# Rectifying half of the choosers' scores on another engine, exponentials behind copies and counts, and bits standing singly

## The chip, the cores and the metric

The kernel runs on one core of a Trainium2 chip. The metric is the device time of one execution in microseconds (us). Engines: PE = TensorE (matrix products into PSUM banks), DVE = VectorE, ACT = ScalarE, POOL = GpSimd, SP = SyncE (which issues the transfers here). Each engine works through its own list of instructions in order, and waits on semaphores for the others.

## The reference

Two blocks on 1024 tokens of 1024 features. The first (a short convolution and a dilated attention) is not touched. The second begins with a sparse attention: a cheap indexer scores every key for every query, the best 256 keys at or before the query are kept, and an attention over a latent of 256 features runs on these alone.

```python
c_q, c_kv, k_idx, w_idx = split(h @ w_in)
q_lat = einsum('bthd,hdc->bthc', q, w_uk) * A_HEAD_DIM ** -0.5
rel   = relu(einsum('bqhd,bsd->bqhs', qb_idx, k_idx))      # 8 indexer heads of 64
score = einsum('bqh,bqhs->bqs', wb, rel)                   # weighted sum over the heads
score = where(key_pos <= q_pos, score, -inf)
_, sel = top_k(score, 256)
logits = einsum('bqhc,bqkc->bqhk', qb_lat, kv_sel) + bias[t5_bucket(dist)]
p = softmax(logits);  o_lat = einsum('bqhk,bqkc->bqhc', p, kv_sel)
```

The output projection, a feed-forward block with a convolution and a norm follow.

## The kernel before, in words

The queries are eight tiles of 128 rows; tile i sees 128(i+1) keys. Tiles 0 and 1 see no more than 256 keys and need no choice. For tiles 2 to 7 there is a *chooser*, in three kinds of work.

**Scores.** For each of eight indexer heads, PE multiplies into one PSUM bank for each 512 keys (L1472; the two banks 4 and 5 are a ring, `t_banks`, which the turned probabilities and outputs of the attention use too). ACT rectifies the bank into the SBUF buffer `relu` (L2218) and multiplies it there by the head's weight (L2229, or L2227 straight into the tile's scores for head 0). POOL adds it to the scores (L2361). The halves u = 0 and 1 of a wide tile (4 to 7) have a room of `relu` each; tiles 2 and 3 use room 0 alone, so that one head's rectification waits for the sum of the head before. `SCORE_ORDER` is 2, 3, 6, 7, 4, 5.

**Rounds** (tiles 2 to 5). DVE finds the 256 best scores of each row in 32 rounds of eight: MAX8 (L1824), then MATCH_VALUE_LOAD and MATCH_REPLACE8 (L1826). A `bound` (L1819) masks the last keys ahead of them, and a `keep_top` (L1830) ends them.

**Bits** (tiles 6 and 7, `HALVED`). The threshold is found by 31 steps of halving, after a `row_sign` (L1838 to L1848): ACT counts the scores beyond the trial threshold (`count`, a Sign with an accumulator, L2235), and DVE sets the next bit from the count (`bit`, L1855 and L1857). A `cut_top` (L1868 to L1899) ends them. Count and bit of one tile form a chain through both engines.

The order of all this is one list, written by the plan's function `latent`. Around the chooser's steps it lays, in turn: the last projection of the queries into the latent (`lat_q` 0 to 7, L1264, whose weights are loaded and split on the way: ACT L1983, POOL L2311), the key products (`k_mul`, 16 steps, PE L1434, ACT copies them out at L2168), the value products (`v_mul`, 16 steps, PE L1446, ACT L2172), and the 64 iterations s of the attention, one for each tile and head in the order of tiles 0, 1, 2, 3, 4, 6, 7, 5. After each `lat_q`, `k_mul` and `v_mul` step a call of `choose` lays up to two or one score steps and then takes steps off the chooser's queue until their guessed cost has caught up with the allowance. In the attention the rest of the queue is spread over the iterations ahead of tile 7's last head. The queue holds the rounds of `ROUNDS_AHEAD`, then the bits of tiles 6 and 7 with the rounds of `ROUNDS_BESIDE` spread among them, the two `cut_top`, and the rounds of `ROUNDS_BEHIND`. A step of a tile first forces out the tile's outstanding scores (`score_up_to`; for tile 6 or 7, those of both), since `row_sign` and the counts write over the buffer that holds the indexer's queries.

Before, the queue has tile 3's rounds ahead of all bits, and a tile's count directly ahead of its bit, tile 6's pair behind tile 7's.

One iteration s of the attention: PE's `logits(s+1)` (L1482); `w_weigh(s)` on DVE (add the mask and the position's bias, find the maximum: L1913, L1917, L1920, L1923; `near_t` is prepared by POOL at L2376); ACT's exponential with its sum (L2241), laid at the same place as `w_weigh(s)`; the chooser's steps; PE's `values(s-3)` (L1502); every fourth iteration the copies of the finished outputs (ACT L2258), their turning (PE L1511) and copying out (ACT L2265); and `turn(s-2)`, the transposition of the probabilities (PE L1492) with its copy on ACT (L2250). So on ACT the exponential of iteration s stands ahead of the iteration's counts and copies, and waits for DVE's maximum.

Of the kernel before, what the change touches and what calls it, by code (L numbers as in the profile page):

```python
# [56 lines left out]

ROUNDS_AHEAD, ROUNDS_BESIDE, ROUNDS_BEHIND = (2, 3), (4,), (5,)
SCORE_ROOM = {2: 0, 3: 1, 4: 2, 6: 3, 7: 4, 5: 0}
# [63 lines left out]
def last_step(i):  # L123
    return HEADS * ORDER.index(i) + HEADS - 1


def relu_before(i, u):

    before = [t for t in SCORE_ORDER[:SCORE_ORDER.index(i)] if P * (t + 1) > u * HALF]
    return before[-1] if before else None  # L130

# [212 lines left out]
class Plan:  # L344
# [420 lines left out]
    def latent(self):  # L765
# [43 lines left out]
        def score(i, hh):  # L809
            rooms = [self.take(t_banks, "relu", i, hh, u) for u in range(-(-P * (i + 1) // HALF))]  # L810
            self.add("score", i, hh, rooms)
# [9 lines left out]
        def bits(i):  # L821

            makes = [[(i, 0.3, lambda: self.add("bound", i)), (i, 1.6, lambda: self.add("row_sign", i))]]
            for j in range(BITS - 1, -1, -1):
                makes.append([(i, 0.0, lambda j=j: self.add("count", i, j))])
                makes.append([(i, 0.4, lambda j=j: self.add("bit", i, j))])
            return makes

# [89 lines left out]
        for s in range(n_s + 4):  # L918
            if s < n_s:
                if s + 1 < n_s:  # L920
                    logits(s + 1)
                if s % HEADS == 0:
                    finish_choice(s)
                self.add("w_weigh", s, l_rooms[s])
                while score_steps and s >= (last_step(room_before(score_steps[0][0])) if room_before(score_steps[0][0]) is not None else 0):
                    score_steps.pop(0)[1]()
                    break
                choose(rate * lasts[s], 0)
            if s % 4 == 0 and 4 <= s <= n_s:
                self.add("w_inverse", s // 4 - 1)  # L930
            if 3 <= s < n_s + 3:
                values(s - 3)
                if s % 4 == 2:
                    self.add("y_out", s // 4 - 1, y_room[0])
            if s >= 4 and s % 4 == 3:
                turn_y((s - 4) // 4)
            if 2 <= s < n_s + 2:
                turn(s - 2)

        self.add("leave_attention")  # L940
# [50 lines left out]
def build(nc, ins, out):  # L991
    ctx = ExitStack()
    with ctx:
# [183 lines left out]
        def refuse_of(refuse, i):  # L1177
            return refuse[:, :, 0:P * (i + 1) // refuse.shape[1]]

        def parts_of(i, n):  # L1180
# [341 lines left out]
        def vector(e, q):  # L1522
            for kind, *a in steps:
# [282 lines left out]
                elif kind == "split_turned":  # L1806
                    n, t, _, rooms = a
                    for u, room in enumerate(rooms):
                        q.wait_ge(*at("w_hi_t", n, u))
                        e.tensor_tensor(w_lo[:, t, 4 * u:4 * u + 4, :], blocks_of(room), w_hi[:, t, 4 * u:4 * u + 4, :].bitcast(F32),  # L1810
                                        ALU.subtract).then_inc(*(up("w_lo_t", n) if u else up("w_lo_t", n, u)))
                elif kind == "enter_late":
                    q.wait_ge(*at("in_causal"))
                    e.memset(causal[:, 0:P], 0.0).then_inc(*up("causal_edge"))
                elif kind == "bound":
                    i, = a
# [155 lines left out]
        def scalar(e, q):  # L1972
            for kind, *a in steps:
# [231 lines left out]
                elif kind == "score":  # L2205
                    i, hh, rooms = a
                    n = P * (i + 1)
                    for u, room in enumerate(rooms):
                        a0, z0 = u * HALF, min((u + 1) * HALF, n)
                        r, wcol = relu[:, u, 0:z0 - a0], w_idx[:, i, hh:hh + 1]  # L2210
                        if hh > 1:
                            q.wait_ge(*at("score_sum", i, hh - 1, u))
                        elif hh == 1:
                            q.wait_ge(*at("relu_w", i, 0, u))
                        elif relu_before(i, u) is not None:
                            q.wait_ge(*at("score_sum", relu_before(i, u), IDX_HEADS - 1, u))
                        q.wait_ge(*at("score", i, hh, u))
                        e.activation(r, bank_of(room)[:, 0:z0 - a0], ACT.Relu).then_inc(*up("relu", i, hh, u))  # L2218
                        q.wait_ge(*at("relu", i, hh, u))
                        if hh == 0:  # L2220
# [6 lines left out]
                            e.activation(scores_of(i)[:, a0:z0], r, ACT.Copy, scale=wcol).then_inc(*up("relu_w", i, hh, u))  # L2227
                        else:
                            e.activation(r, r, ACT.Copy, scale=wcol).then_inc(*up("relu_w", i, hh, u))  # L2229
                elif kind == "count":  # L2230
# [5 lines left out]
                                 bias=cut_bits[:, c:c + 1].bitcast(F32), scale=cut[:, c, 1:2], accum_out=cut[:, c, 0:1]).then_inc(*up("count", i, j))  # L2236
                elif kind == "w_weigh":
                    s, room = a
                    row, st = w_prob[:, s % RING, 0:P * (tile_of(s) + 1)], w_stat[:, s % RING, :]
# [65 lines left out]
        def gpsimd(e, q):  # L2305
            for kind, *a in steps:
# [44 lines left out]
                elif kind == "score":  # L2351
                    i, hh, rooms = a
                    n = P * (i + 1)
                    if hh:
                        for u in range(len(rooms)):
                            a0, z0 = u * HALF, min((u + 1) * HALF, n)
                            o = scores_of(i)[:, a0:z0]
                            q.wait_ge(*at("relu_w", i, hh, u))
                            if hh > 1:
                                q.wait_ge(*at("score_sum", i, hh - 1, u))  # L2360
                            e.tensor_tensor(o, o, relu[:, u, 0:z0 - a0], ALU.add).then_inc(*up("score_sum", i, hh, u))  # L2361
                elif kind == "w_weigh":
# [183 lines left out]
```

## Time and profile before

| | us |
|---|---|
| median of 3 runs | 3106.21 (3103.26 to 3109.88) |
| the profiled execution | 3105.43 |
| its span, first to last instruction | 3103.6 |
| lat_q stage, from its first product at | 1784.9 |
| k_mul stage, from | 1845.7 |
| v_mul stage, from | 1896.5 |
| attention: logits of tile 0, 1, 2, 3, 4 from | 1929.7, 1951.0, 1973.5, 2007.3, 2058.4 |
| weighing of tile 4's first head on DVE | 2071.0 |

The mean granted TensorE clock of the span is 0.954 of full speed. A row of a view of windows gives the window and its length, then for PE, PEld (weight loads), DVE, ACT and POOL the busy time with the number of instructions, then the granted clock (1.00 is 2.4 GHz, 0.50 is 1.2 GHz), DMA's share and GB/s. A row of a timeline gives start, duration, engine, line and operation, and in brackets how long the engine was idle before it and what it waited for.

### The profile page before, as it was taken

To read this page: it belongs to the slowest core of one execution; us is meant where nothing else is said; L and a number is where in the kernel's file an instruction comes from. 1 tells how busy PE (TensorE), PEld (TensorE's weight loads), DVE (VectorE), ACT (ScalarE), POOL (GpSimd) and SP (SyncE) were. 2 spreads that over 40 slices of the span, in tenths; PEclk is the share of its full clock that TensorE was granted. 3 is DMA by queue.
4 is the path that set the end of the run, shared out by engine and by line. 5 is a ranking of instruction groups with operands and counts; after the bars stand their busy time and mean duration, and the time that the engine had idled before them with its cause. 6 is when DMAs were issued, how large, how long until landed. Compare 5 with 4: busy or idle time off the path is not lost. (4 is left out here: it accounts for less than half of the span.)

```text
span 3103.6 us, 33800 instructions
## 1 busy us (share of the span) xinstructions
PE 2827.3 (91%) x13053; PEld 2273.3 (73%) x13053; DVE 1403.5 (45%) x2702; ACT 1143.6 (37%) x2155; POOL 991.0 (32%) x669
## 2 busy tenths in 40 slices
PE   5999998699999999999989997677898999999998
PEld 4777877488788888887867644445686888888886
DVE  5443445446446364464445268659534212212224
ACT  5111112343444444434434478864514212112122
POOL 2222232344334344343322354121233323223231
PEclk8999999799999999999989998779999999999998
DMA  5332232232222222222221210000111111111111
GB/s 199 88 86 76 77 88 68 99 83 63 62 56 69 56 62 63 56 67 58 56 76 34 76 56 21 1 1 1 62 41 41 41 55 48 44 52 43 52 42 67
DMA packets 302778, 185.23 MB, mean 60 GB/s; under 512 B 11742, under 2 KB 296986, under 8 KB 301338
## 3 DMA queue, kind: packets, MB, share of 16 engines
q1 hardware_dynamic: 301466, 178.88, 19.7%
q10 hardware_dynamic: 1152, 4.19, 0.4%
q8 instruction: 103, 1.69, 0.2%
q14 instruction: 57, 0.47, 0.0%
HBM read 169.77 MB, written 13.28 MB: 59 GB/s over the span
## 5 line engine op out<-in xcount | busy, mean ns | idle before, releaser
L1264 PE MATMUL psum<-h_hi_t,w_hi_t 128*128 128x512 f32 x2576 | 1046.8, 406 | 74.9 <-POOL w_lo_t L2311 46.1
L1264 PE MATMUL psum<-h_hi_t,w_lo_t 128*128 128x512 f32 x2576 | 1015.8, 394 | 0.0
L1264 PE MATMUL psum<-h_lo_t,w_hi_t 128*128 128x512 f32 x2576 | 1015.3, 394 | 0.0
L2311 POOL TENSOR_TENSOR w_lo_t<-w_raw_t,w_hi_t 128x1024 fp32r<-128x1024 f32 (+4 forms) x223 | 484.0, 2170 | 1619.1 <-ACT w_hi_t L1983 1619.1
L1264 PEld LDWEIGHTS psum<-h_hi_t,w_hi_t 128*128 128x128 f32 x2576 | 491.4, 191 | 188.3 <-issue 54.8
L1264 PEld LDWEIGHTS psum<-h_hi_t,w_lo_t 128*128 128x128 f32 x2576 | 490.5, 190 | 106.9
L1264 PEld LDWEIGHTS psum<-h_lo_t,w_hi_t 128*128 128x128 f32 x2576 | 491.7, 191 | 97.6 <-issue 0.5
L1983 ACT ACTIVATE w_hi_t<-w_raw_t 128x1024 fp32r<-128x1024 f32 (+4 forms) x223 | 211.5, 949 | 522.3 <-DMA w_raw_t<-in_conv_w_in 242.4
L1646 DVE SCALAR_TENSOR_TENSOR x_t<-psum,mod_t,x_t 128x512 f32<-128x512 f32 x128 | 95.9, 750 | 305.5 <-PE psum L1264 305.4
L2099 ACT ACTIVATE prob_t<-prob_t,stat_t 128x256 f32<-128x256 f32 (+2 forms) x192 | 88.2, 460 | 240.6 <-DVE stat_t L1728 240.6
L1693 DVE TENSOR_TENSOR rot_t<-psum,cos_t 128x512 f32<-128x512 f32 x96 | 66.1, 689 | 210.6 <-PE psum L1264 192.6
L1264 PE MATMUL psum<-f_hi_t,w_hi_t 128*128 128x512 f32 x352 | 136.9, 389 | 0.0
L1264 PE MATMUL psum<-f_lo_t,w_hi_t 128*128 128x512 f32 x352 | 136.9, 389 | 0.0
L1264 PE MATMUL psum<-f_hi_t,w_lo_t 128*128 128x512 f32 x352 | 136.9, 389 | 0.0
L1502 PEld LDWEIGHTS psum<-v_tok_l_t,w_prob_t_t 128*128 128x128 f32 x576 | 76.3, 205 | 69.6 <-ACT w_prob_t_t L2250 63.6
L1502 PE MATMUL psum<-v_tok_l_t,w_prob_t_t 128*128 128x128 f32 x576 | 87.0, 300 | 43.2 <-ACT w_prob_t_t L2250 42.9
L1482 PE MATMUL psum<-x_t,q_t 128*128 128x512 f32 (+3 forms) x192 | 85.8, 562 | 40.3 <-DVE w_stat_t L1917 21.7
L1947 DVE TENSOR_SCALAR f_cv_t<-u_pad_t,par_b_t 128x1024 f32<-128x1024 f32 x22 | 16.6, 753 | 233.2 <-ACT u_pad_t L2285 233.2
L2080 ACT ACTIVATE swp_t<-psum 64x512 f32<-64x512 f32 x96 | 57.1, 595 | 163.3 <-DVE rot_t L1693 162.8
L1768 DVE TENSOR_SCALAR prob_t<-prob_t,share_t 128x256 f32<-128x256 f32 (+2 forms) x192 | 117.1, 662 | 0.0
L1699 DVE TENSOR_TENSOR swp_t<-swp_t,sin_t 128x512 f32<-128x512 f32 x96 | 69.7, 726 | 102.3 <-ACT swp_t L2081 102.0
L1704 DVE TENSOR_TENSOR qk_t<-rot_t,swp_t 128x512 f32<-128x512 f32 x96 | 113.4, 1182 | 3.3
(257 smaller groups left out, 3957.2 us busy)
## 6 DMA issues: line engine op xcount, KB each, us to landing
w_raw_t<-in_dil_w_in SPq DMA_DIRECT2D x64, 512.0 KB, 4.3
w_raw_t<-in_ada_w SPq DMA_DIRECT2D x48, 512.0 KB, 5.6
w_raw_t<-in_f_w_in SPq DMA_DIRECT2D x44, 512.0 KB, 3.8
w_raw_t<-in_conv_w_in SPq DMA_DIRECT2D x32, 512.0 KB, 4.5
w_raw_t<-in_w_mod SPq DMA_DIRECT2D x32, 512.0 KB, 5.5
w_first_t<-in_w_mod SPq DMA_DIRECT2D x8, 1024.0 KB, 14.0
x_park<-x_t SPq DMA_DIRECT2D x2, 4096.0 KB, 11.9
x_t<-x_park SPq DMA_DIRECT2D x16, 512.0 KB, 6.1
```

Source lines behind the costliest of these rows:

```text
L1264: done = e.matmul(bank_of(room), wp[:, s, k, :], ap[:, k, half_of(h)], start=(k == 0 and i == 0), stop=(k == kt - 1 and i == 2))
L1482: done = e.matmul(bank_of(room)[:, a0:z0], q_all[:, hd, i * P:(i + 1) * P], k_all[:, hd, a0:z0], start=True, stop=True)
L1502: done = e.matmul(blocks_of(room)[:, s % 4, :], w_prob_t[:, s % 2, j, :], v_tok_l[:, j, hd * P:(hd + 1) * P], start=(j == 0), stop=(j == i))
L1646: e.scalar_tensor_tensor(out=x[:, d, half_of(h)], in0=bank_of(room), scalar=mod[:, gate_col:gate_col + 1], in1=x[:, d, half_of(h)], op0=AL ...
L1693: e.tensor_tensor(rot[:, b % 2, :], bank_of(room), cos[:, half_of(h)], ALU.mult).then_inc(*up("rope_cos", gi, j, h))
L1699: e.tensor_tensor(sines, sines, sin[:, half_of(h)], ALU.mult).then_inc(*up("rope_sin", gi, j, h))
L1704: e.tensor_tensor(to, cosines.rearrange("p (i c) -> p i c", c=r), sines.rearrange("p (i c) -> p i c", c=r), ALU.add).then_inc(*up("qk", gi ...
L1768: e.tensor_scalar(row, row, share[:, g, t:t + 1], None, ALU.mult).then_inc(*up("p", hd, j))
L1983: e.activation(w_hi[:, s, 0:kt, :], w_raw[:, n % RAW, 0:kt, :], ACT.Copy).then_inc(*up("w_hi", n))
L2080: e.activation(to[0:DH // 2, :], bank_of(room)[DH // 2:DH, :], ACT.Copy).then_inc(*up("rope_swap", gi, j, h, 0))
L2099: e.activation(row, row, ACT.Exp, bias=stat[:, hd % 2, 2, c:c + 1], scale=D_SCALE, accum_out=stat[:, hd % 2, 1, c:c + 1]).then_inc(*up("p_ ...
L2311: e.tensor_tensor(w_lo[:, s, 0:kt, :], w_raw[:, n % RAW, 0:kt, :], w_hi[:, s, 0:kt, :].bitcast(F32), ALU.subtract).then_inc(*up("w_lo", n))
```

## The change

It has four parts.

1. **Rectification.** Of a wide tile's score (more than 512 keys, tiles 4 to 7) the second half, and of tiles 2 and 3 the odd heads, are rectified and weighted by DVE, in one `tensor_scalar` from PSUM (maximum with 0, times the weight) into room 1 of `relu` (for head 0 into the scores). ACT keeps room 0, with two instructions as before. The bank is given back by whichever engine read it. `rectified_before` says whose sum a room's next use waits for. The DVE instructions stand in DVE's list where the score step stands in the plan. POOL's sums stay.
2. **Exponentials.** `w_exp(s)` is a step of its own at the end of iteration s: on ACT it stands behind the iteration's counts, output copies and the copies of `turn(s-2)`.
3. **Bits.** A tile's next count is laid directly behind the bit that it needs, and the units of tiles 6 and 7 alternate singly, with the spare rounds between them.
4. **Rounds.** Tile 3's rounds move from ahead of the bits to among them.

By the plan, the first count then stands at the fourth key product instead of the eighth value product, and all of tile 7's scores that are still open are forced out there. Up to the first logits the new order lays 36 counts (before 16); 26 are left for the attention (before 46), and 29 rounds of tile 4 (before 24). From the first weighing of tile 4 on, the order of the steps is the same in both, but for the place of `w_exp`.

```diff
-ROUNDS_AHEAD, ROUNDS_BESIDE, ROUNDS_BEHIND = (2, 3), (4,), (5,)
+ROUNDS_AHEAD, ROUNDS_BESIDE, ROUNDS_BEHIND = (2,), (3, 4), (5,)
...
-def relu_before(i, u):
...
+def half_room(i, hh, u):
+
+    return u if P * (i + 1) > HALF else hh % 2
+
+
+def rectified_before():
+
+    before, last = {}, [None, None]
+    for i in SCORE_ORDER:
+        for hh in range(IDX_HEADS):
+            for u in range(-(-P * (i + 1) // HALF)):
+                r = half_room(i, hh, u)
+                if r == 0 or hh:
+                    before[i, hh, u], last[r] = last[r], (i, hh, u)
+    return before
...
-            rooms = [self.take(t_banks, "relu", i, hh, u) for u in range(-(-P * (i + 1) // HALF))]
+            rooms = [self.take(t_banks, "relu_v" if half_room(i, hh, u) else "relu", i, hh, u) for u in range(-(-P * (i + 1) // HALF))]
...
-            makes = [[(i, 0.3, lambda: self.add("bound", i)), (i, 1.6, lambda: self.add("row_sign", i))]]
+            makes = [[(i, 0.3, lambda: self.add("bound", i)), (i, 1.6, lambda: self.add("row_sign", i)),
+                      (i, 0.0, lambda: self.add("count", i, BITS - 1))]]
             for j in range(BITS - 1, -1, -1):
-                makes.append([(i, 0.0, lambda j=j: self.add("count", i, j))])
                 makes.append([(i, 0.4, lambda j=j: self.add("bit", i, j))])
+                if j:
+                    makes[-1].append((i, 0.0, lambda j=j: self.add("count", i, j - 1)))
...
                 turn(s - 2)
+            if s < n_s:
+                self.add("w_exp", s)
...
+                elif kind == "score":
+                    i, hh, rooms = a
+                    n = P * (i + 1)
+                    for u, room in enumerate(rooms):
+                        if not half_room(i, hh, u):
+                            continue
...
+                        to = relu[:, 1, 0:z0 - a0]
+                        if hh == 0:
+                            to = scores_of(i)[:, a0:z0]
...
+                        q.wait_ge(*at("score", i, hh, u))
+                        e.tensor_scalar(to, bank_of(room)[:, 0:z0 - a0], 0.0, w_idx[:, i, hh:hh + 1], ALU.max, ALU.mult).then_inc(
+                            *up("relu_v", i, hh, u))
...
                     for u, room in enumerate(rooms):
+                        if half_room(i, hh, u):
+                            continue
...
-                elif kind == "w_weigh":
-                    s, room = a
+                elif kind == "w_exp":
+                    s, = a
...
-                            e.tensor_tensor(o, o, relu[:, u, 0:z0 - a0], ALU.add).then_inc(*up("score_sum", i, hh, u))
+                            e.tensor_tensor(o, o, relu[:, half_room(i, hh, u), 0:z0 - a0], ALU.add).then_inc(*up("score_sum", i, hh, u))
```

## Rows read from the trace of the kernel before

**Rows 1.** The page: busy time, share and instructions of each engine.
```profile
PE 2827.3 (91%) x13053; PEld 2273.3 (73%) x13053; DVE 1403.5 (45%) x2702; ACT 1143.6 (37%) x2155; POOL 991.0 (32%) x669
```

**Rows 2.** Windows: key products, value products, the gap, and two stretches behind.
```profile
1845.70:1896.50 50.80, 50.80 (x164) 27.45 (x161) 47.13 (x100) 44.53 (x83) 32.31 (x30) 1.00 0.07 21
1896.50:1919.10 22.60, 22.34 (x97) 17.85 (x96) 19.88 (x58) 18.09 (x32) 7.52 (x7) 1.00 0.14 39
1919.10:1929.70 10.60, 0.01 (x1) 0.01 (x1) 7.69 (x26) 10.60 (x20) 0.00 (x0) 0.74 0.06 17
...
2071.00:2107.00 36.00, 20.29 (x99) 15.36 (x100) 27.11 (x67) 10.77 (x27) 4.94 (x7) 0.76 0.00 0
2107.00:2192.00 85.00, 70.32 (x425) 51.17 (x424) 82.27 (x182) 38.53 (x84) 11.80 (x16) 1.00 0.00 1
```

**Rows 3.** Windows: attention of tiles 0, 1, 2 and 3, and to tile 4's weighing.
```profile
1929.69:1950.97 21.28, 9.19 (x30) 6.73 (x30) 13.87 (x53) 15.02 (x36) 3.44 (x7) 0.50 0.00 1
1950.97:1973.45 22.48, 15.37 (x62) 10.78 (x62) 16.70 (x59) 19.41 (x53) 5.78 (x8) 0.69 0.00 0
1973.45:2007.33 33.88, 17.07 (x87) 11.52 (x86) 23.10 (x88) 26.55 (x62) 5.85 (x9) 0.93 0.00 1
2007.33:2058.43 51.10, 43.00 (x142) 22.84 (x142) 24.12 (x89) 42.72 (x90) 15.82 (x18) 0.78 0.00 0
2058.43:2071.04 12.61, 7.63 (x38) 5.65 (x36) 6.47 (x22) 10.11 (x22) 3.48 (x5) 0.86 0.00 1
```

**Rows 4.** Waits in 1929.7 to 2071: us in total, times, longest us.
```profile
DVE cut_off_t L1855 <- ACT q_idx_t L2235: 38.5, 22, 5.2
...
PE psum L1502 <- ACT w_prob_t_t L2250: 31.4, 17, 3.6
...
ACT w_prob_t L2241 <- DVE w_stat_t L1920: 13.4, 11, 2.1
```

**Rows 5.** Timeline: one head of tile 2's scores.
```profile
1776.08 0.49 ACT L2218 ACTIVATE relu_t<-psum 128x384 f32<-128x384 f32 x1 [1.10 <-POOL work_t L2361]
1776.60 0.61 ACT L2229 ACTIVATE relu_t<-relu_t,w_idx_t 128x384 f32<-128x384 f32 x1
...
1777.29 0.99 POOL L2361 TENSOR_TENSOR work_t<-work_t,relu_t 128x384 f32<-128x384 f32 x1 [1.25 <-ACT relu_t L2229]
```

**Rows 6.** Timeline of PE: the position bias and lat_q 4.
```profile
1793.68 0.48 PE L1414 MATMUL psum<-x_t,rel_t 32*8 32x384 f32 x1 [4.49 <-DMA x_t<-in_bucket_hot]
...
1815.36 0.77 PE L1264 MATMUL psum<-cq_hi_t,w_hi_t 128*128 128x512 f32 x1 [1.76 <-POOL w_lo_t L2311]
```

**Rows 7.** Groups of DVE by line and form, 1771.7 to 1929.7.
```profile
L1855 DVE TENSOR_SCALAR cut_off_t<-cut_t 128x1 int32<-128x1 f32 x14 | 3.0, 211 | 4.3 <-ACT q_idx_t L2235 4.2
...
L1810 DVE TENSOR_TENSOR w_lo_t<-psum,w_hi_t 128x512 fp32r<-128x512 f32 x4 | 2.6, 686 | 22.6 <-ACT w_hi_t L2160 22.6
...
L1830 DVE TENSOR_SCALAR work_t<-work_t 128x384 f32<-128x384 f32 x1 | 0.8, 837 | 0.0
...
L1830 DVE TENSOR_SCALAR work_t<-work_t 128x512 f32<-128x512 f32 x1 | 0.4, 427 | 0.0
```

**Rows 8.** Timeline of DVE: two rounds of tile 3 begin, one round apart.
```profile
1859.40 0.69 DVE L1824 MAX8 top_t<-work_t 128x8 f32<-128x512 f32 x1
...
1860.91 0.69 DVE L1824 MAX8 top_t<-work_t 128x8 f32<-128x512 f32 x1
```

**Rows 9.** Timeline of ACT at the end of the value products.
```profile
1917.77 1.13 ACT L2235 ACTIVATE q_idx_t<-keep_t,cut_bits_t,cut_t 128x896 bf16<-128x896 f32 x1
...
1918.88 1.23 ACT L2235 ACTIVATE q_idx_t<-keep_t,cut_bits_t,cut_t 128x1024 bf16<-128x1024 f32 x1
...
1920.11 0.58 ACT L2172 ACTIVATE v_tok_l_t<-psum 128x512 f32<-128x512 f32 x1
```

**Rows 10.** Windows: the granted clock in two stretches of the attention.
```profile
1980.00:1985.00 5.00, 2.65 (x16) 1.86 (x16) 4.59 (x18) 4.50 (x10) 1.46 (x2) 1.00 0.00 0
...
2015.00:2035.00 20.00, 19.16 (x46) 10.54 (x46) 10.82 (x37) 15.09 (x32) 6.38 (x7) 0.53 0.00 0
```

More of the change, by code:

```diff
@@ L124, in last_step @@
     return HEADS * ORDER.index(i) + HEADS - 1
-def relu_before(i, u):
-    before = [t for t in SCORE_ORDER[:SCORE_ORDER.index(i)] if P * (t + 1) > u * HALF]
-    return before[-1] if before else None
+def half_room(i, hh, u):
[9 more added lines that the diff above has]
+    return before
 def room_before(i):
@@ L1178, in refuse_of, with rectified, added_up @@
             return refuse[:, :, 0:P * (i + 1) // refuse.shape[1]]
+        room_taken = rectified_before()
+        def rectified(i, hh, u):
+            return ("relu_v" if half_room(i, hh, u) else "relu_w"), i, hh, u
+        def added_up(i, hh, u):
+            return ("score_sum", i, hh, u) if hh else rectified(i, hh, u)
         def parts_of(i, n):
@@ L1812, in vector @@
                 elif kind == "enter_late":
+                    q.wait_ge(*at("token_sum", "c", 0, 1))
                     q.wait_ge(*at("in_causal"))
                     e.memset(causal[:, 0:P], 0.0).then_inc(*up("causal_edge"))
+                elif kind == "score":
[4 more added lines that the diff above has]
+                            continue
+                        a0, z0 = u * HALF, min((u + 1) * HALF, n)
+                        to = relu[:, 1, 0:z0 - a0]
+                        if hh == 0:
+                            to = scores_of(i)[:, a0:z0]
+                            if SCORE_ROOM[i] > 1:
+                                q.wait_ge(*at("spread", "c", 1, 1))
+                            if room_before(i) is not None:
+                                q.wait_ge(*at("weighed", last_step(room_before(i))))
+                                q.wait_ge(*at("near", last_step(room_before(i))))
+                        elif room_taken[i, hh, u]:
+                            q.wait_ge(*at(*added_up(*room_taken[i, hh, u])))
+                        q.wait_ge(*at("w_idx"))
+                        q.wait_ge(*at("score", i, hh, u))
+                        e.tensor_scalar(to, bank_of(room)[:, 0:z0 - a0], 0.0, w_idx[:, i, hh:hh + 1], ALU.max, ALU.mult).then_inc(
+                            *up("relu_v", i, hh, u))
                 elif kind == "bound":
@@ L2208, in scalar @@
                     for u, room in enumerate(rooms):
+                        if half_room(i, hh, u):
+                            continue
                         a0, z0 = u * HALF, min((u + 1) * HALF, n)
[L2210 to L2216, printed above, removed]
+                        r, wcol = relu[:, 0, 0:z0 - a0], w_idx[:, i, hh:hh + 1]
+                        if room_taken[i, hh, u]:
+                            q.wait_ge(*at(*added_up(*room_taken[i, hh, u])))
                         q.wait_ge(*at("score", i, hh, u))
@@ L2226, in scalar @@
                                 q.wait_ge(*at("near", last_step(room_before(i))))
-                            e.activation(scores_of(i)[:, a0:z0], r, ACT.Copy, scale=wcol).then_inc(*up("relu_w", i, hh, u))
-                        else:
-                            e.activation(r, r, ACT.Copy, scale=wcol).then_inc(*up("relu_w", i, hh, u))
+                            r = scores_of(i)[:, a0:z0]
+                        e.activation(r, relu[:, 0, 0:z0 - a0], ACT.Copy, scale=wcol).then_inc(*up("relu_w", i, hh, u))
                 elif kind == "count":
@@ L2357, in gpsimd @@
                             o = scores_of(i)[:, a0:z0]
-                            q.wait_ge(*at("relu_w", i, hh, u))
-                            if hh > 1:
-                                q.wait_ge(*at("score_sum", i, hh - 1, u))
-                            e.tensor_tensor(o, o, relu[:, u, 0:z0 - a0], ALU.add).then_inc(*up("score_sum", i, hh, u))
+                            q.wait_ge(*at(*rectified(i, hh, u)))
+                            q.wait_ge(*at(*added_up(i, hh - 1, u)))
+                            e.tensor_tensor(o, o, relu[:, half_room(i, hh, u), 0:z0 - a0], ALU.add).then_inc(*up("score_sum", i, hh, u))
                 elif kind == "w_weigh":
```

## The prediction

> **What bounds the kernel now.** I read the page first, then the windows of the stages that the diff touches, then the waits in them, then single instructions. On the page PE is busy for 91% of the span [rows 1]; that average hides the stretch that matters. The windows by stage show it. In the key products PE is busy for all of 50.8 us, and in the value products for 22.3 of 22.6 us: PE is the bound there, and work on other engines is free as long as it keeps up [rows 2]. Then PE stands still for 10.6 us, while ACT is busy throughout: the copies of the last values stand behind counts [rows 2, 9]. From the first logits to the weighing of tile 4 (141.4 us) nobody is full. ACT is the busiest, at 15.0 of 21.3, 19.4 of 22.5, 26.6 of 33.9 and 42.7 of 51.1 us [rows 3], except for tile 3, where PE's 43.0 us, much of it at half clock, lie level with ACT's. The waits say how ACT holds the others [rows 4]: DVE's bits wait 38.5 us for counts, PE's values wait 31.4 us for turned probabilities that ACT copies behind counts, and ACT itself waits 13.4 us for DVE's maximum before an exponential. Behind 2071 DVE has the two `cut_top` and tile 5's rounds (27.1 of 36.0, 82.3 of 85.0 us) [rows 2].
>
> **The sum**, against the profiled 3105.4 us (1.8 us of it outside the span, 0.8 us under the median; I give the result at the median, 3106.2).
>
> *Price of the rectification.* No row shows a one-input DVE instruction from PSUM of this width. The nearest are a two-input one from PSUM, 0.69 us for 512, and one-input ones from SBUF, 0.43 for 512 and once 0.84 for 384 [rows 7]. I take the PSUM row, 0.69, as it reads the same memory, and by its width 0.55 for 384, 0.45 for 256, 0.3 for 128, keeping 0.43 and 0.84 as ends. DVE then gets 4 x 0.55 (tile 2), 4 x 0.69 (tile 3), 8 x 0.55 (6), 8 x 0.69 (7), 8 x 0.3 (4) and 8 x 0.45 (5): 21 us, with ends of 13 and 34. ACT loses 0.49 + 0.61 for each 384 [rows 5], by width 1.3 for 512, 0.87 for 256, 0.65 for 128: 41 us. Neither is time by itself; what counts is where they lie.
>
> *Tile 2's scores and lat_q.* Before lat_q the heads go round a chain: rectify 0.49, weight 0.61, sum 0.99, then the next [rows 5], some 2.24 us a head, 17.8 for eight. With a second room two heads share one round: ACT's 1.10 and DVE's 0.55 lie beside each other, and POOL's two sums (1.98) fit into 2.25. Seven us go, between 4 (if POOL's queue sets the pace) and 8. They reach PE, since SP issues the transfer that PE's bias rows wait 4.49 us for behind a split that POOL does after these sums. Later the wait of 1.76 for POOL's split [rows 6], and some 1 us at half clock behind it, go as tile 3's rectifications also pair. I take 10 us (6 to 11): key products from 1835.7. The rectifications of tiles 3 and 6 stand in DVE's list ahead of three or four rounds each and beside PE's products; I cost them at nothing there. Without that cover they are 10 us.
>
> *Forced scores.* Three heads of tile 7 go beside products at PE's pace (50.8 / 16, or some 3.3 us each), then five in a row, with no product between. POOL's two sums (1.3 each, from 0.99 by width [rows 5]) and ACT's next rectification, which waits for one of them, give 2.65 us a head. 3 x 3.3 + 5 x 2.65 = 23 us, and 1.5 for the row sign: the first count runs at 1860.
>
> *From there to the first logits.* Counts take 1.11 and 1.23, mean 1.17, a copy 0.48, from start to start [rows 9]; a round of tile 3 takes 1.51 [rows 8], of tile 4 by width 1.7; a bit is two operations of 0.21 [rows 7], 0.42. Eight key steps with tile 4's scores: ACT 8 x (0.48 + 1.25) + 10 x 1.17 = 25.5, DVE 9 x 1.51 + 8 x 0.42 + 8 x 0.3 + 2 = 21.4, PE 23: I take 28. Five more: DVE 7 x 1.51 + 6 x 0.42 = 13.1, more than ACT's 9: 13.5. Value products: DVE 16 x 1.51 + 3 x 1.7 + 21 x 0.42 + 0.7 = 38.8, ACT 16 x 0.48 + 20 x 1.17 = 31, PE 22.3: 40. In all 81.5 us, so logits(0) at 1941.5, 12 later than the 1929.7 of before. Ends: 76 (DVE's 73 nearly full, 1936) and 95 (a fifth lost to turns between the two engines, 1955). Queued behind each waiting bit on DVE are the next rounds and rectifications, and behind those PE's bank; queued behind each waiting count on ACT are the copies of keys and values, and PE's product banks behind those. POOL has 18 of 50.8 us free here [rows 2], and no transfer is moved.
>
> *Attention.* 26 counts remain of 46, 20 x 1.17 = 23 us less on ACT, and 7 us less of tile 5's rectification. DVE loses 20 bits (8.4) and gains five rounds (8.5) and 3.6 of rectification. So DVE becomes the busier engine: some 14.2, 16.1, 23.0 and 28 us in the four tiles, against ACT's 11.5, 14.7, 20.7 and 27.5 [rows 3]. ACT, the busiest before, filled 0.71 to 0.86 of the time. With the exponential moved behind the counts, ACT no longer waits for the maximum ahead of work that is ready, so I take 0.83 to 0.88 for DVE: 17, 18.5 and 26 us for tiles 0 to 2 (before 21.3, 22.5, 33.9). Tile 3 stays with PE, at 42 (before 51.1). The stretch to the weighing loses two counts, 11 (before 12.6). Sum 114.5 instead of 141.4, 27 less; ends 100 and 130 (fill of 0.95 with PE at full clock, or of 0.7).
>
> *Exponentials.* Their own part is in that fill. What is late next: exp(s) now ends an iteration later, but its turn on PE stands two iterations behind. That hides it; without that cover 0.7 us an iteration would show. Behind 2071 the order is the same and DVE is the bound [rows 2]: nothing. The stages after it only shift.
>
> Weighing of tile 4 at 1941.5 + 114.5 = 2056 instead of 2071: 15 us less, **3091**.
>
> **The rivals.**
>
> *B, tile 3 at full clock.* From 2015 to 2035 PE is 96% busy at a granted 0.53, close to 1.2 GHz, while at 1980 it is granted 1.00 with 2.65 of 5 us busy [rows 10]. What PE did before was to wait and to run short products, and the 10.6 us of standstill had brought 0.50 to tile 0 [rows 2, 3]. If the standstill and the waits for copies go, the products of tiles 0 and 3 run at 2.4 GHz: PE's 43.0 at a mean of 0.78 become some 34, tile 3 takes 37 instead of 42, and tiles 0 to 2 lose 5 more with a DVE fill of 0.95. 1940 + 104 = 2044: 3079. Against it: the 20 us at half clock came with PE all but full, so something besides idleness holds the clock down. The Trainium skill's "TensorE: Matmul & The Clock Gate", section "What's actually happening", has it that an idle stretch brings the half clock and sustained work the full one. By that rule tile 3 would run at full clock and the sum would come out with B; the 20 us here run against it, so B stays behind my forecast.
>
> *C, moved and not saved.* If the bit and count chains and the rounds between them take turns rather than overlap, the stretch of the products takes 95 us and eats what the attention gains: logits(0) at 1955, weighing at 2069.5: 3105. For it: DVE and ACT have 73 and 66 us to do there, PE only 52 (73.1 less three products and tile 7's heads), so the bound that PE gave is gone. Against it: with two tiles' chains in flight ACT was full before [rows 2, 9].
>
> *D, slower: PE starved of banks.* One of the two score banks is now given back by DVE, whose list is in order, so a rectification can stand behind a round (1.51) and a bit that waits for a count. PE then waits within each key step. If that brings its clock to half, as the gap did in tile 0 [rows 3], its 52 us become up to 104, some 95, and the five forced heads add 5: logits(0) near 1966, weighing at 2081 with the same attention, 3116. It decides once the stretch from the first count to the logits lasts over 96 us, where the gain of 15 is gone. Against it: the full clock at 53% busy [rows 10], and that tile 4's halves on DVE are short. The dear end of the price, 0.84, pushes the same way by at most 13 us.
>
> *The change does less than it says* is part of C: in the forced run and in tile 2 POOL's sums, which stay, may set the pace however quick the rectification is.
>
> **How the numbers follow.** Forecast 0.47, B 0.20, C 0.17, D 0.16. The predicted time is the forecast's. 0.2%, about what a measurement of this kernel can tell from no change, is 6.2 us. Faster: nearly all of the forecast, and B: 0.64. Same: C and a little of the forecast's tail: 0.20. Slower: D, 0.16. The early logits (1936) with the attention's short end (100) give 2036, 35 us less: 3071. The late logits (1955) with a long attention (123) give 2078, 7 more: 3113. These hold C and the near part of D, and leave out some 0.1 of D and a little beyond B. The forecast's own range, 3080 to 3100, is the same sum with half of these ends.
>
> **What would show it.** Right: the waits of POOL's sums on ACT in tile 2's scores halve and key products start near 1836; DVE rectifications of 512 near 0.69; the first count near 1860; logits(0) near 1942, with DVE over 85% busy in the value products; the wait of ACT's exponential for the maximum nearly gone; weighing of tile 4 near 2056; later stages of equal length. Wrong: PE's clock under 1.00 in the key products (D); logits(0) beyond 1950 (C); tile 3 in under 38 us at a clock over 0.9 (B); or a stage behind 2071 that changes its length, for which this sum has no term.

## The result and the profile after

The changed kernel takes 3074.4 us (median of 4, 3073.7 to 3080.3) against 3105.8: a ratio of 0.9899, with a 95% interval of 0.9887 to 0.9911, or 31 us less. The forecast was 15 less; the direction and the range held, the size did not. The profiled execution is the longest of the four (3080.3); it begins its first score 2.1 us later than the profiled one of before (1773.8 against 1771.7), and what follows the attention takes 861.3 us in it against 859.1; over all traces of this case that part takes 858.9 to 863.5. So stages are compared by their lengths.

The windows of the changed kernel, in order: lat_q, key products, value products up to the first logits, then from there to the weighing of the first head of tiles 1, 2, 3 and 4 (columns as in [rows 2, 3]). The last four are cut at weighings on DVE; [rows 3] and the prediction cut a tile at its first logits on PE, so single tiles of the two can't be compared.

```profile
1781.93:1838.10 56.17, 52.53 (x171) 29.68 (x171) 36.13 (x86) 31.45 (x56) 29.49 (x30) 0.93 0.23 68
1838.10:1898.60 60.50, 57.46 (x162) 30.60 (x161) 45.25 (x114) 41.85 (x70) 33.80 (x31) 0.86 0.06 18
1898.60:1943.96 45.36, 26.20 (x98) 18.19 (x96) 43.63 (x123) 40.88 (x71) 5.61 (x4) 0.88 0.08 23
1943.96:1960.47 16.51, 11.79 (x40) 9.04 (x40) 14.74 (x53) 13.82 (x37) 4.18 (x8) 0.51 0.00 1
1960.47:1980.45 19.98, 14.10 (x66) 9.93 (x64) 17.71 (x57) 16.22 (x47) 5.79 (x8) 0.83 0.00 1
1980.45:2005.20 24.75, 17.86 (x94) 10.96 (x92) 22.96 (x82) 20.59 (x51) 5.09 (x7) 1.00 0.00 1
2005.20:2044.58 39.38, 32.80 (x157) 19.54 (x156) 32.12 (x102) 32.84 (x69) 19.34 (x23) 1.00 0.00 1
```

Key products begin 64.3 us behind the first score (before 74.0). They and the value products are longer than before (60.5 and 45.4 against 50.8 and 33.2 [rows 2]), and PE is no longer full in them. From the first logits to tile 4's weighing it takes 100.6 us instead of 141.4 [rows 3], with DVE busy for 0.89, 0.89, 0.93 and 0.82 of the four windows. Behind that weighing the rest of the attention keeps its length to within 1 us (172.6 against 173.5).

The waits of ACT from the first logits to tile 4's weighing, in the changed kernel. No wait of an exponential is among them; the counts wait for bits now.

```profile
ACT q_idx_t L2280 <- DVE cut_bits_t L1905: 10.4, 13, 1.5
ACT w_prob_t_t L2295 <- PE psum L1517: 2.8, 3, 1.6
```

The same view of the kernel before has, beside the 13.4 us of [rows 4], a second row of the exponential's, for the narrow tiles, which the prediction left out:

```profile
ACT w_prob_t L2241 <- DVE w_stat_t L1923: 7.2, 8, 2.5
```

The groups of DVE's new rectification (times in us and ns), by width:

```profile
L1861 DVE TENSOR_SCALAR relu_t<-psum,w_idx_t 128x512 f32<-128x512 f32 x11 | 8.2, 746 | 19.6 <-PE psum L1497 17.7 <-POOL keep_t L2405 1.9
L1861 DVE TENSOR_SCALAR relu_t<-psum,w_idx_t 128x384 f32<-128x384 f32 x11 | 6.8, 614 | 20.4 <-PE psum L1497 11.3 <-POOL keep_t L2405 5.5 <-POOL work_t L2405 3.6
L1861 DVE TENSOR_SCALAR relu_t<-psum,w_idx_t 128x256 f32<-128x256 f32 x7 | 3.3, 478 | 1.1 <-PE psum L1497 1.0
L1861 DVE TENSOR_SCALAR relu_t<-psum,w_idx_t 128x128 f32<-128x128 f32 x7 | 2.4, 348 | 3.3 <-POOL keep_t L2405 3.1 <-PE psum L1497 0.2
```

ACT's timeline in the forced scores and at the first count, and PE's at the first logits, of the changed kernel:

```profile
1851.83 0.60 ACT L2264 ACTIVATE relu_t<-psum 128x512 f32<-128x512 f32 x1 [1.38 <-POOL keep_t L2405]
...
1854.56 0.60 ACT L2264 ACTIVATE relu_t<-psum 128x512 f32<-128x512 f32 x1 [1.37 <-POOL keep_t L2405]
...
1860.19 0.60 ACT L2264 ACTIVATE relu_t<-psum 128x512 f32<-128x512 f32 x1 [1.47 <-PE psum L1497]
...
1867.85 0.60 ACT L2216 ACTIVATE x_t<-psum 128x512 f32<-128x512 f32 x1 [3.49 <-PE psum L1459]
1869.13 0.60 ACT L2264 ACTIVATE relu_t<-psum 128x512 f32<-128x512 f32 x1 [0.69 <-PE psum L1497]
...
1870.39 1.12 ACT L2280 ACTIVATE q_idx_t<-keep_t,cut_bits_t,cut_t 128x896 bf16<-128x896 f32 x1
...
1943.96 1.22 PE L1507 MATMUL psum<-x_t,q_t 128*128 128x128 f32 x4 [12.33 <-ACT v_tok_l_t L2220]
```

The first forced heads take 2.73 us and wait for POOL's sum; the last three take 2.82 and wait for PE, whose score products then take 0.79 us each where the first took 0.50. PE stands still for 12.3 us ahead of the first logits, longer than before, behind copies of values on ACT. In the window of the value products DVE is busy for 43.6 of 45.4 us.

### The profile page after: what moved, and what is told of

The parts are those of the page before. It is cut to its first block, busy times and chain, and to the rows that moved or that the text cites. A ratio compares the mean times of both kernels' runs of the same rounds, so it can differ in the third digit from the quotient of the medians.

```text
span 3078.5 us, 33756 instructions
## 1 busy us (share of the span) xinstructions
PE 2826.4 (92%) x13053; PEld 2274.7 (74%) x13053; DVE 1421.9 (46%) x2742; ACT 1107.7 (36%) x2075; POOL 991.5 (32%) x669
## 4 chain that ended last, share of the span: by engine, by line
PE 76%; DVE 11%; issue 3%; POOL 3%; ACT 3%; DMA 2%; SPq 1%; DVEq 0%; POOLq 0%; ACTq 0%
PE psum L1289 64%; PE psum L1405 3%; PE psum L1354 2%; DVE top_t L1872 2%; DVE work_t L1874 2%; DMA w_raw_t<-in_conv_w_in 1%; POOL w_lo_t L2356 1%; PE psum L1383 1%; PE psum L1527 1%; DVE w_raw_t L1589 1%; PE psum L1422 1%; PE psum L1497 1%; PE psum L1344 1%; DVE w_raw_t L1586 1%; SPq L2455 1%
## 5 line engine op out<-in xcount | busy, mean ns | idle before, releaser
L2367 POOL TENSOR_TENSOR w_raw_t<-w_raw_t 128x512 f32<-128x512 f32 x96 | 105.6, 1100 | 7.5
L1405 PEld LDWEIGHTS psum<-prob_t_t,v_tok_t 128*128 128x128 f32 (+1 forms) x768 | 97.8, 191 | 9.8 <-issue 2.8
```

The lines of the kernel that those rows point to most:

```text
L1405: done = e.matmul(to, v_tok[g][0:n, ch, :], prob_t[0:n, j % 2, s, q0:q0 + n_q], start=(s == 0 and j in (0, 2)), stop=(j == BUNDLES - 1 and ...
L2367: e.tensor_tensor(block[:, 0:k, :], block[:, 0:k, :], block[:, k:2 * k, :], ALU.add).then_inc(*up("mod_tree_g", c, k))
```

## The experiments

Four parts make few independent ones; I call them **R** (rectification), **E** (exponentials) and **B** (bits and rounds). All eight combinations of the three were run. Ratios are to the kernel before, timed on the same chip; gains are the ratio's part of 3105.8 us. The stage lengths are worked out from the starts of the first score, of the first key, value and logits products, of tile 4's first weighing and of the output product in each trace. R alone is not clear of noise: its interval reaches 1.

| parts | ratio (95%) | gain | to key products | key products | to first logits | to tile 4's weighing | to output |
|---|---|---|---|---|---|---|---|
| none | 1 | 0 | 74.0 | 50.8 | 33.2 | 141.4 | 173.5 |
| R | 0.9991 (0.9982 to 1.0) | 3 | 64.3 | 52.0 | 42.0 | 138.2 | 173.6 |
| E | 0.9924 (0.9907 to 0.994) | 24 | 75.3 | 50.8 | 33.2 | 121.4 | 171.4 |
| B | 0.9973 (0.9963 to 0.9982) | 8 | 75.5 | 64.2 | 41.5 | 110.5 | 173.4 |
| R, E | 0.9914 (0.9897 to 0.993) | 27 | 63.8 | 52.1 | 42.0 | 116.7 | 171.2 |
| R, B | 0.995 (0.9935 to 0.9965) | 16 | 64.4 | 60.1 | 45.4 | 111.2 | 173.3 |
| E, B | 0.9962 (0.9949 to 0.9975) | 12 | 73.9 | 65.9 | 41.5 | 104.3 | 171.7 |
| R, E, B: the change | 0.9899 (0.9887 to 0.9911) | 31 | 64.3 | 60.5 | 45.4 | 100.6 | 172.6 |

**Exponentials alone (E).**

```diff
+            if s < n_s:
+                self.add("w_exp", s)
...
-                elif kind == "w_weigh":
-                    s, room = a
+                elif kind == "w_exp":
+                    s, = a
```

> The kernel before, with the exponentials alone moved to the end of their iteration. Theory F (the gain beyond the forecast comes from ACT no longer standing in wait for DVE's maximum with ready work behind it): the stretch from the first logits to the weighing of tile 4 falls from 141 to 120 to 130 us, the time to 3086 to 3096. Rival L (the 20 fewer counts and the halved rectification alone make the attention shorter; the place of the exponential is worth nothing): under 3 us, 3103 or more.

3082.5 us, 3.5 under F's range: a step moved by two added lines and a changed name gives three quarters of the whole gain. The windows of the attention, as above for tiles 0 to 3:

```profile
1929.60:1951.78 22.18, 11.57 (x39) 8.93 (x40) 16.11 (x62) 18.25 (x45) 4.17 (x8) 0.50 0.01 1
1951.78:1974.04 22.26, 14.24 (x66) 9.82 (x64) 17.86 (x64) 20.87 (x56) 5.82 (x8) 0.82 0.00 0
1974.04:2001.68 27.64, 18.09 (x93) 11.30 (x94) 22.28 (x86) 26.96 (x65) 5.09 (x7) 1.00 0.01 1
2001.68:2051.02 49.34, 37.35 (x156) 22.53 (x155) 27.90 (x103) 46.47 (x98) 19.34 (x23) 0.90 0.00 1
```

and its row of ACT's waits for the maximum, where before there were two of 13.4 and 7.2:

```profile
ACT w_prob_t L2243 <- DVE w_stat_t L1925: 1.1, 1, 1.1
```

ACT does the same work as before, and fills 0.94 to 0.98 of tiles 1 to 3. Of its 20.6 us of waits 19.5 are gone, and the stretch is 20.0 shorter. Theory F stands and L falls. The rest of the attention is 2 us shorter too (171.4 instead of 173.5), where the forecast had nothing.

**The change without the exponentials (R, B).** The first hunk of E taken out of the changed kernel again, the step's name back to `w_weigh`.

> The changed kernel with the exponentials back where w_weigh stands. F: the stretch from the first logits to the weighing of tile 4 grows from 101 to 110 to 120 us, the time to 3083 to 3093. L: within 3 us of the changed kernel's 3074.

3091.8 us and 111.2 in the attention, both as F said. The waits of the exponentials are back, in full, though 20 counts fewer stand in ACT's list:

```profile
ACT w_prob_t L2284 <- DVE w_stat_t L1966: 17.5, 14, 2.4
ACT w_prob_t L2284 <- DVE w_stat_t L1969: 5.6, 11, 0.8
```

**Rectification alone (R).** Old rounds, bits and exponentials with the diff's `half_room` and its users.

> The kernel before with VectorE's rectification alone (old rounds, old bits, old place of the exponentials). Both theories: key products 10 us earlier, first logits 9 to 11 earlier, tile 3 of the attention some 5 us shorter as ACT loses 7 us of tile 5's scores; 3089 to 3096. If VectorE's list held PSUM banks (the slower rival of the prediction), the key products would take over 54 us and the time would be over 3100.

A miss: 3102.7. Key products come 9.7 us earlier, as expected, but the first logits stand where they were, 158.3 us behind the first score. The windows of the key products and of the value products up to the logits:

```profile
1839.15:1891.18 52.03, 51.15 (x163) 27.34 (x162) 49.44 (x110) 31.40 (x51) 32.17 (x29) 1.00 0.07 21
1891.18:1933.14 41.96, 23.95 (x98) 18.68 (x97) 35.73 (x99) 28.34 (x49) 7.49 (x7) 0.82 0.08 25
```

PE's key products have the full clock and are held by DVE for 0.9 us only. DVE is all but full in the key products (49.4 of 52.0 us, before 47.1 of 50.8 [rows 2]) with tile 3's rounds still ahead of the bits. In the value products (ACT's timeline, then PE's waits) the first count waits for them, the value copies stand behind that count, and PE behind the copies:

```profile
1910.81 1.13 ACT L2276 ACTIVATE q_idx_t<-keep_t,cut_bits_t,cut_t 128x896 bf16<-128x896 f32 x1 [7.80 <-DVE cut_bits_t L1892]
```

```profile
PE psum L1467 <- ACT v_tok_l_t L2216: 7.5, 1, 7.5
```

So the gain of lat_q comes out as a wait one stage later.

**All but the rectification (E, B).** The three other parts on the kernel before.

> The changed kernel with all rectification back on ACT (new rounds, bits and exponentials). Tile 2's scores and lat_q lose their 10 us, and ACT has 8 x 1.3 more in tile 7's forced scores and 5 in tile 4's: 3084 to 3094. If the half clock in tile 3 (before) came from the standstill and the waits ahead of it and not from the scores' load, tile 3 keeps a clock over 0.9 here; if it came with ACT's rectification of tile 5's scores, the clock there falls under 0.85 again.

3093.8, at the upper end of what was expected, and 12 us slower than E alone by the ratios. The key products with the forced scores:

```profile
1845.16:1911.05 65.89, 63.55 (x163) 33.92 (x162) 33.80 (x97) 59.00 (x108) 34.20 (x32) 0.77 0.06 17
```

ACT is the fullest of the helpers there (59.0 of 65.9), and PE's clock is 0.77. Tile 3's clock was 0.91, just over the 0.9 of the first reading, by which the half clock did not come with ACT's rectification of tile 5's scores. The standstill ahead of tile 0 was 12.3 us here, longer than before, so it alone did not bring that half clock either; that the waits did is not shown.

**Bits and rounds alone (B).**

```diff
-ROUNDS_AHEAD, ROUNDS_BESIDE, ROUNDS_BEHIND = (2, 3), (4,), (5,)
+ROUNDS_AHEAD, ROUNDS_BESIDE, ROUNDS_BEHIND = (2,), (3, 4), (5,)
```

with the diff's `bits`.

> The kernel before with the new rounds and bits alone. If the moved counts gain in the attention by themselves, as the forecast had it (27 us there, 12 to 23 lost ahead of it, since all rectification stays on ACT): 3100 to 3106, with first logits near 181 and the stretch to tile 4's weighing at 112 to 120 us. If they gain nothing without the rectification, because ACT has lost in the forced scores what it saves later: 3106 to 3115.

3098.8, a little under the first reading. The attention's stretch is 30.9 us shorter, the first logits 23.1 later. So the moved counts gain what the forecast said of them, and more (27 us there). They overlap with E: with E in place B takes 17 us off the stretch, not 31, and without R the loss ahead of it is larger than that.

**Rectification and exponentials (R, E).** The changed kernel with old rounds and old bits.

> The rectification and the exponentials' place together, with the old rounds and old bits. If the moved counts are needed for the gain (the forecast's reading: 23 us less on ACT in the attention): first logits 158 us behind the first score as in the kernel before, the attention to tile 4's weighing over 115 us, 3080 to 3085. If the place of the exponential has taken ACT's waits and the rectification the load of tile 3, the moved counts only shift work from the attention into the value products: attention 108 to 113, 3073 to 3079, level with the changed kernel.

3080.3, by all three signs the first reading: the attention takes 116.7 us. Tile 3, where ACT loses tile 5's second halves, falls from 49.3 to 44.5, with ACT still the fullest; the first logits stay at 158. B is worth the remaining 5 us by the ratios, whose intervals overlap.

**The exponentials' place in all four pairs.** Four pairs of kernels differ in E alone. The waits of ACT for the maximum from the first logits to tile 4's weighing, without E, are 20.6 us with neither R nor B, 23.2 with R, 17.1 with B, and 23.1 with both. The rows of R and then of B:

```profile
ACT w_prob_t L2282 <- DVE w_stat_t L1964: 16.0, 12, 2.3
ACT w_prob_t L2282 <- DVE w_stat_t L1967: 7.2, 8, 2.5
...
ACT w_prob_t L2243 <- DVE w_stat_t L1922: 11.5, 13, 1.9
ACT w_prob_t L2243 <- DVE w_stat_t L1925: 5.6, 11, 0.8
```

By the table E shortens that stretch by 20.0, 21.5, 6.2 and 10.6 us. So the rows give the price with the old rounds, and only a third to a half of it comes with the new ones. There ACT's counts wait for DVE's bits instead: 10.4 us in the change, as shown above, and 7.2 in E, B:

```profile
ACT q_idx_t L2239 <- DVE cut_bits_t L1861: 7.2, 11, 0.9
```

**Bits or rounds.** The changed kernel with one half of B undone. `old_bits` restores the pairing of count and bit:

> The changed kernel with the old pairing of count and bit, and tile 3's rounds among the bits. If singly standing bits matter by themselves, ACT's waits for bits in the value products and DVE's waits for counts grow by over 8 us: 3080 or more. If only the place of the rounds matters: 3072 to 3077.

3075.7 (0.9898, 0.9883 to 0.9912), the same as the change within the noise: that bits stand singly shows no gain by itself, though it moves time between stages (the key products take 64.2 us instead of 60.5, the attention 95.7 instead of 100.6). `old_rounds` restores the order of tile 3's rounds:

> The changed kernel with tile 3's rounds ahead of all bits again, so that the counts begin in the value products and tile 7's scores stand one by one beside the key products. If the moved counts are needed: first logits near 160, attention over 112, 3078 to 3084. If they only shift work: 3072 to 3077, with key products of 52 us instead of 60.

3085.6 (0.9926, 0.9912 to 0.9941), just over the first reading's range: slower than with both new, and by the median slower than with both old (R, E), whose interval overlaps its own. The key products were 51.8 us, as expected of mere shifting, but the logits came at 160.5 and the attention took 120.5. Of the two halves it is the place of the rounds that the change needs.

**The clock of tile 3.** In the kernel before:

```diff
-                    for a0 in range(0, n, HALF):
+                    for a0 in [a0 for a0 in range(0, n, HALF) for _ in range(2 if 12 <= s < 25 else 1)]:
```

> The kernel before, with each logits product of iterations 12 to 24 (end of tile 1, tile 2, first of tile 3) made twice into the same bank; the second one writes the same numbers. PE is busy for 17 of 34 us there, so the copies lie in its idle time. If the half clock in tile 3 (2015 to 2035) is a cause of its length, tile 3 then runs at a clock over 0.95 and its weighings take under 50 us instead of 55: 3097 to 3101. If it only goes along with ACT's waits and load: 3104 to 3108, whatever the clock.

3109.1 (1.0004, 0.9995 to 1.0014), 1 us over the second reading's range, with the kernel before at 3107.5 beside it. Windows of tile 2 and tile 3 with the doubled products:

```profile
1979.70:2015.21 35.51, 24.26 (x108) 15.34 (x108) 22.38 (x87) 27.83 (x64) 5.09 (x7) 0.95 0.00 1
2015.21:2070.41 55.20, 40.96 (x156) 24.47 (x155) 27.86 (x102) 45.71 (x95) 19.30 (x23) 0.85 0.00 1
```

The clock rose less than I had hoped, from 0.78 to 0.85, and took 3.2 us off PE's 44.2 in that window; the window took 55.2 us as before. In as far as the clock could be moved, tile 3's length did not follow it. What a clock of 1.00 there would give the kernel before was not reached, so that part stays open.

**Filling VectorE's idle time.** The change leaves DVE idle for 20 of the 56.2 us of lat_q, and full ahead of the logits. First try:

```diff
-            choose(3.2, 2)
+            choose(4.4, 2)
...
+        queue, spare = queue + spare[:12], spare[12:]
```

> A try for a faster version: the changed kernel with an allowance of 4.4 instead of 3.2 for each lat_q, and twelve of tile 3's rounds ahead of the bits. VectorE is busy for 36 of 56 us in lat_q and for 18 of 25 in the forced scores, and full while PE stands still for 12 us ahead of the first logits. If it is VectorE's rounds that set the first logits, they come 6 to 12 us earlier and the time is 3062 to 3069. If its in-order list then holds score banks in lat_q, that stage grows by over 4 us and the time stays at 3072 to 3078.

3085.3: the second case in its mechanism, but over 7 us beyond its range. Lat_q, and PE's waits for DVE in it:

```profile
1779.97:1845.43 65.46, 57.58 (x172) 32.62 (x171) 46.23 (x111) 30.56 (x54) 28.86 (x28) 0.84 0.20 59
```

```profile
PE psum L1498 <- DVE relu_t L1862: 2.7, 1, 2.7
PE psum L1498 <- DVE keep_t L1862: 2.1, 1, 2.1
```

DVE did 10 us more there, and lat_q took 9.3 more: the rectifications behind the rounds held PE's score banks for 4.8 us, and the clock was 0.84 (0.93 in the change). That is the mechanism of rival D, but not in the change's own order. Two things were altered at once here, the allowance and the twelve rounds; which of them costs what is not shown.

Then three others. `part8` is `old_bits` with eight of tile 3's rounds ahead of the bits and the old allowance:

```diff
         spare = [step for i in ROUNDS_BESIDE for step in rounds(i)]
+        queue, spare = queue + spare[:8], spare[8:]
```

> The changed kernel with the old pairing of count and bit (3075.7) and eight of tile 3's rounds ahead of the bits. VectorE is idle for 7 of 25 us in the forced scores: if the rounds fill that, first logits 4 to 6 us earlier, 3069 to 3073. If the later begin of the counts costs as much: 3074 to 3080.

`mix` is R and E with tiles 7 and 4 left to ACT, in two rooms; `mix16` has `old_bits` with sixteen rounds ahead and the same tiles left to ACT.

```diff
+def on_vector(i, hh, u):
+
+    return half_room(i, hh, u) and i not in (7, 4)
```

> Rectification and exponentials with the old rounds and bits (3080), but tiles 7 and 4 rectified by ACT alone in their two rooms. In that kernel VectorE's rounds set the first logits while ACT is busy for 31 of 52 us in the key products. If so, taking 8 us off VectorE there brings the first logits to 148 to 152 us behind the first score instead of 158, and 3071 to 3075. If ACT's counts set them: 3079 to 3082.

> Both: sixteen of tile 3's rounds ahead of the bits, tiles 7 and 4 rectified by ACT alone. With fewer forced scores in a row and 8 us off VectorE: 3064 to 3071. If ACT's rectifications stand in the way of counts and copies, as with all of them on ACT (key products 66 us): 3078 or more.

`mix` takes 3073.9 (0.9886, 0.9872 to 0.9901): the first logits come at 150.5 instead of 157.8, as expected if VectorE sets them. So the time of the change can be had without B. `mix16` takes 3073.9 too, between its two ranges; ACT is full in its value products (42.4 of 43.0 us). `part8` takes 3068.7, just under its first range. Key products and value products of its base `old_bits`, then its own key products, value products and tile 1:

```profile
1838.17:1902.39 64.22, 59.06 (x163) 31.26 (x162) 43.86 (x114) 41.33 (x70) 34.12 (x31) 0.84 0.06 17
1902.39:1947.26 44.87, 26.97 (x98) 19.57 (x96) 42.97 (x121) 40.18 (x70) 5.61 (x4) 0.82 0.08 24
...
1836.96:1889.67 52.71, 52.09 (x162) 28.28 (x161) 47.04 (x119) 37.78 (x62) 32.00 (x29) 0.98 0.07 21
1889.67:1931.64 41.97, 25.00 (x98) 18.32 (x96) 38.89 (x110) 39.68 (x71) 7.34 (x6) 0.87 0.09 25
...
1948.68:1967.37 18.69, 11.69 (x66) 7.74 (x64) 17.25 (x59) 16.96 (x49) 5.80 (x8) 1.00 0.00 1
```

With eight rounds ahead, seven of tile 7's eight scores stand beside key products again: these take 52.7 us instead of 64.2 (60.5 in the change), at a clock of 0.98, and the logits come 14 us earlier than in `old_bits` (11 than in the change), not 4 to 6. The attention takes 100.0 us, 4 more than in `old_bits` and as long as in the change. Timed again beside the changed kernel, and with bits standing singly:

> The same kernel as part8, timed again beside the changed kernel: 3067 to 3070.

> The changed kernel itself, timed again: 3073 to 3076, 4 to 7 us over part8_again.

> Eight rounds of tile 3 ahead, with bits standing singly as in the changed kernel. If the pairing does not matter (as between the changed kernel and the one with old pairing, 3074.4 and 3075.7): 3067 to 3070. If it matters where the lists are full: over 3072 or under 3065.

3067.1 (3065.6 to 3070.0) against 3074.1 (3073.3 to 3075.3) for the change: the fastest version, 7 us under it and 38 under the kernel before (0.9876, 0.9861 to 0.9891). With single bits it takes 3070.1, at the edge of the range for no difference; its ratio lies within the interval of the paired one's.

## Why the prediction was right in direction and wrong in size

**Tile 2 and lat_q: right.** 10 us forecast, 9.7 measured: 5.1 ahead of lat_q's first product and 4.6 in it, where the wait of the bias rows fell from 4.5 [rows 6] to 1.4. The rectification costs 0.75, 0.61, 0.48 and 0.35 where I took 0.69, 0.55, 0.45 and 0.3, about a tenth more, and PE's waits for it in lat_q are 0.8 us.

**Up to the first logits: right in sum.** 12 us later forecast, 12.2 measured. Inside, two errors cancelled, which is luck. The first count came at 1870.4, or 1868 by the first score, and not at 1860. The five forced heads are not where it was lost: from the fourth head's rectification to the row sign they took 13.9 us, and 13.25 were reckoned. But the fourth head began 13.7 us behind the first key product instead of 9.9, the row sign took 2.0 instead of 1.5, and behind it 2.6 us more went by, as the count stands in ACT's list behind the copy of the fourth key product and tile 4's first head. From the first count on it took 73.6 us, not 81.5; the two chains did overlap with the rounds, so C is out.

**The attention: wrong.** 27 us forecast, 40.7 measured. The step that failed is the one on the exponentials: "their own part is in that fill". I let their place raise a fill from 0.71 to 0.86 of ACT to 0.83 to 0.88 of DVE. Without them the change takes 111.2 us there, close to my 114.5, and 3091.8 in all, where I had said 3091; in the sum the forecast is that of the change without part 2. By tile that nearness is partly luck: cut at logits, as in the prediction, the kernel without part 2 takes 13.6, 21.1, 24.2, 44.8 and 7.5 us where I had 17, 18.5, 26, 42 and 11. The change takes 13.0, 20.4, 21.8, 37.0 and 8.4. Their part is 10.6 us of the attention and 16 of the time on top of the rest, and 20 and 24 alone. The profile had the price in two rows. ACT was the busiest engine, and a wait in its own list was idle time of the bound: 13.4 and 7.2, together 20.6 us. I quoted one of the rows, took it as an efficiency, and missed the other. Their sum is the price only where ACT stays the bound: without part 2 the changed kernel has DVE busier than ACT in all four windows (33.7 against 31.8 us in tile 3's), and there 23.1 us of rows gave 10.6.

**Rival B came nearest in time (3079), and its sign for tile 3 came.** Cut at logits, as B had it, tile 3 took 37.0 us at a clock of 1.00 (before 51.1 at 0.78 [rows 3]), where B said 37:

```profile
1999.16:2036.16 37.00, 32.04 (x143) 17.73 (x142) 29.79 (x96) 33.14 (x69) 16.30 (x20) 1.00 0.00 1
```

"Tile 3 stays with PE, at 42" was wrong, then: PE is busy for 32.0 of these 37.0 us, less than ACT. But B's premise did not come: the standstill ahead of tile 0 grew from 10.6 to 12.3 us, and tile 0 ran at 0.51. Three things speak against the clock as the cause of the gain. `warm` moved it, as far as it did, without moving the time. Cut at weighings, tile 3 took 41.6, 44.5, 46.3, 47.2 and 49.3 us in the combinations whose clock there lies between 0.90 and 0.93 (in this order: E, B; R, E; R, B; B alone; E alone), and 45.6 in `old_rounds` at 0.80. And E alone took 4.2 us off tile 0 (17.1 instead of 21.3, cut at logits) at a clock of 0.50 in both. What stays open is how much of tile 3 belongs to the clock: 7.8 of the 10.6 us that part 2 gives in the change lie there (37.0 instead of 44.8), and the clock went from 0.92 to 1.00. The rule of the Trainium skill that stood beside B ("TensorE: Matmul & The Clock Gate", "What's actually happening") would have sustained work bring the full clock; the 20 us at 0.53 with PE 96% busy [rows 10] are not explained by it, nor by a run here.

**D's sign came, but not its mechanism.** PE's clock in the key products was 0.86. It was low in the forced scores and just behind them, and full from the first count to the end of the key products, where D had put the trouble:

```profile
1847.00:1872.00 25.00, 24.17 (x49) 9.77 (x47) 14.06 (x36) 11.94 (x20) 17.55 (x14) 0.73 0.00 0
1870.39:1898.60 28.21, 26.01 (x96) 16.73 (x96) 24.08 (x65) 26.86 (x47) 14.18 (x15) 1.00 0.07 19
```

In R alone, where all eight of these heads stand beside key products, the clock of that stage is 1.00. In the change's key products PE waited 0.4 us for DVE's rectifications and 2.7 for ACT's; DVE held banks for long only in `fill_a`. D's own sum was also off: 1860, 95 and 5 make 1960 and not 1966, which gives 3110 instead of 3116.

**The parts do not add.** By the table R is worth 3 us alone and 20 beside E and B; B gains 8 alone, loses 12 beside E, and gains 5 beside R and E. The forecast had taken them as a sum.

## What to carry to other kernels

On the engine that bounds a stage, add up the rows of its own waits before anything else: an instruction that waits for another engine, with ready work queued behind it and its result not needed for two iterations, belongs at the end of the iteration. The sum of those rows was close to what the move gave while that engine stayed the bound (20.0 us of 20.6, 21.5 of 23.2), and well above it once another engine was as full (6.2 of 17.1, 10.6 of 23.1). Moving work ahead of a stage pays only as far as the stage before has room on the same engine; a few steps moved (eight rounds here) can be worth more than all or none. Parts of a change that act on one engine's list are measured in combination, not added.

## What was not expected of the hardware

A VectorE instruction that reads 512 floats from PSUM, takes the maximum with 0 and multiplies by a column took 0.746 us, more than the subtraction of two inputs from PSUM and SBUF (0.69 [rows 7]). And doubling PE's products in idle time raised the granted clock of the next window only from 0.78 to 0.85.
